# The residual's weight and bias after the first norm: from GpSimd to VectorE, in quarters

### What is the reference?

```python
x = layer_norm(ALPHA * x + mix, ln1_g[l], ln1_b[l])
up = x @ ffn_w_up[l]
gate = causal_dwconv(x @ ffn_w_gate[l], ffn_conv_w[l], ffn_conv_b[l])
f = (jax.nn.gelu(gate, approximate=True) * up) @ ffn_w_down[l]
x = layer_norm(ALPHA * x + f, ln2_g[l], ln2_b[l])
```

### What does the change do?

GpSimd's four operations on `res` are taken out. VectorE does the same arithmetic in the first four iterations of the first feed-forward half, a quarter of the columns (512) for both row tiles in each iteration, as one multiplication and one addition on 128x(2x512) elements. They stand between its weight splits of that iteration. The loop body becomes a function, and the first half's loop is cut in two, of four and two iterations. `res_made` counts to 8 instead of 4.

```diff
                 if half == 0:
-                    sp.wait_ge(res_made, 2 * TOK)
+                    sp.wait_ge(res_made, 8)
...
-            pool.wait_ge(ln_loaded, 32)
-            pool.wait_ge(ln_turned, 8)
-            for t in range(TOK):
-                nc.gpsimd.tensor_tensor(res[:, t, :], res[:, t, :], ln_gb[:, 0, :], ALU.mult).then_inc(res_made, 1)
-                pool.wait_ge(res_made, 2 * t + 1)
-                nc.gpsimd.tensor_tensor(res[:, t, :], res[:, t, :], ln_gb[:, 1, :], ALU.add).then_inc(res_made, 1)
...
+            def residual_affine(i):
+                cols = ds(i * 512, 512)
+                part = res[:, :, cols]
+                dve.wait_ge(ln_loaded, 32)
+                dve.wait_ge(ln_turned, 8)
+                nc.vector.tensor_tensor(part, part, ln_gb[:, 0:1, cols].broadcast_to([P, TOK, 512]), ALU.mult).then_inc(res_made, 1)
+                dve.wait_ge(res_made, i * 2 + 1)
+                nc.vector.tensor_tensor(part, part, ln_gb[:, 1:2, cols].broadcast_to([P, TOK, 512]), ALU.add).then_inc(res_made, 1)
...
+            def gated(half, i, affine):
...
-                    refill(i, 16, base, range(8, 16), SLIM)
+                refill(i, 16, base, range(8, 12), SLIM)
+                if affine:
+                    residual_affine(i)
+                refill(i, 16, base, range(12, 16), SLIM)
...
             for half in range(2):
-                with dve.Fori(0, 6) as i:
...
+                if half == 0:
+                    with dve.Fori(0, 4) as i:
+                        gated(0, i, True)
+                    with dve.Fori(4, 6) as i:
+                        gated(0, i, False)
+                else:
+                    with dve.Fori(0, 6) as i:
+                        gated(1, i, False)
...
-                    dve.wait_ge(res_made, 2 * TOK)
+                    dve.wait_ge(res_made, 8)
```

More of the change, by code:

```diff
@@ L1164, in _ @@
                 refill(0, 0, UNITS["out"], LN_REFILLS[m], SLIM)
-            for half in range(2):
-                name = f"ff{half}"
-                with dve.Fori(0, 6) as i:
[L1169 to L1184, removed]
-                    refill(i, 16, base, range(8, 16), SLIM)
[L1187 to L1195, removed]
@@ new lines, in gated @@
+            def gated(half, i, affine):
+                name = f"ff{half}"
+                base = UNITS[name]
+                refill(i, 16, base, range(2, 8), SLIM)
+                dve.wait_ge(unit_used, i * 16 + (base + 8))
+                for k in range(3):
+                    if k:
+                        dve.wait_ge(ff_conv, i * 11 + (66 * half + 4 * k))
+                    for c in range(4):
+                        src = acc_of(name, 0)[c // 2][:, c % 2 * T:c % 2 * T + T - k]
+                        tap = column(i, 4, PAR_FW + 2 * FT_HALF * (2 - k) + FT_HALF * half + c)
+                        if k == 0:
+                            done = nc.vector.tensor_scalar(gate_c[:, c, :], src, tap,
+                                                           column(i, 4, PAR_FB + FT_HALF * half + c), ALU.mult, ALU.add)
+                        else:
+                            done = nc.vector.scalar_tensor_tensor(gate_c[:, c, k:T], src, tap, gate_c[:, c, k:T], ALU.mult, ALU.add)
+                        done.then_inc(acc_free if k == 2 and c == 3 else ff_conv, 1)
+                refill(i, 16, base, range(8, 12), SLIM)
+                if affine:
+                    residual_affine(i)
+                refill(i, 16, base, range(12, 16), SLIM)
+                dve.wait_ge(unit_used, i * 16 + (base + 16))
+                dve.wait_ge(ff_gelu, i + (6 * half + 1))
+                for b in range(2):
+                    nc.vector.tensor_tensor(f_raw[:, 2 * b:2 * b + 2, :], acc_of(name, 1)[b][:, :].rearrange("p (k t) -> p k t", k=2),
+                                            gate_c[:, 2 * b:2 * b + 2, :], ALU.mult).then_inc(acc_free if b else ff_prod, 1)
+                dve.wait_ge(ff_hi, i + (6 * half + 1))
+                nc.vector.tensor_tensor(f_t[:, ds(i * 4, 4), 1, :], f_raw[:, :, :],
+                                        f_t[:, ds(i * 4, 4), 0, :].bitcast(F32), ALU.subtract).then_inc(ff_lo, 1)
+                refill(i, 16, base, range(16, 18), SLIM)
@@ L1196, in _ @@
+            for half in range(2):
+                if half == 0:
[3 more added lines that the diff above has]
+                        gated(0, i, False)
+                else:
+                    with dve.Fori(0, 6) as i:
+                        gated(1, i, False)
                 name = f"down{half}"
                 if half == 0:
-                    dve.wait_ge(res_made, 2 * TOK)
+                    dve.wait_ge(res_made, 8)
```

### Where does the old version spend its time?

How to read it: one execution, slowest core, us unless ns; L and a number is a source line. 1 busy time by engine, 2 the same in 40 slices (tenths; PEclk the granted TensorE clock), 3 DMA queues, 4 the chain that set the end, 5 groups by cost and what they waited for, 6 DMA issues and landing times.

```text
span 1756.6 us, 32091 instructions
## 1 busy us (share of the span) xinstructions
PE 1717.6 (98%) x13020; PEld 1636.3 (93%) x13020; DVE 1033.9 (59%) x1182; ACT 844.4 (48%) x1027; POOL 51.1 (3%) x34
## 2 busy tenths in 40 slices
PE   7999999999999999999998999999999999999996
PEld 7999999999999999999877999999889999999885
DVE  5696695444455656556558555556454565656556
ACT  5567566444446656644335444444333444444332
POOL 0000000000000000000003000000000000000002
PEclk9999999999999999999998999999999999999998
DMA  8464453566544343456744555566555555555551
GB/s 295 141 209 158 150 198 128 193 215 199 185 149 168 119 169 131 156 192 218 261 144 144 183 179 187 191 218 200 192 191 186 186 191 190 179 182 190 192 192 72
DMA packets 157141, 317.14 MB, mean 181 GB/s; under 512 B 6008, under 2 KB 11800, under 8 KB 156312
## 3 DMA queue, kind: packets, MB, share of 16 engines
q1 hardware_dynamic: 157080, 316.28, 54.3%
HBM read 314.16 MB, written 2.10 MB: 180 GB/s over the span
## 4 chain that ended last, share of the span: by engine, by line
PE 94%; DVE 4%; ACT 1%; issue 1%; DMA 0%; DVEq 0%; SPq 0%; ACTq 0%
PE bank L268 69%; PE bank L295 20%; PE bank L491 2%; DVE w_lo L246 1%; PE bank L561 1%; PE bank L548 1%; PE bank L280 1%; DVE act_t L1162 1%; ACT s_buf L794 1%; PE bank L539 0%; DVE s_buf L1035 0%; DVE res L1223 0%; DMA x_tok<-in_x_dram 0%; DVE res L1219 0%; DVE smax L1039 0%
## 5 line engine op out<-in xcount | busy, mean ns | idle before, releaser
L268 PE MATMUL bank<-act_t,w_hi 128*128 128x256 f32 x5952 | 1065.6, 281 | 16.0 <-DVE act_t L1162 10.9
L246 DVE TENSOR_TENSOR w_lo<-raw,w_hi 128x1024 fp32r<-128x1024 f32 (+1 forms) x552 | 703.5, 1287 | 619.8 <-ACT w_hi L239 619.7
L239 ACT ACTIVATE w_hi<-raw 128x1024 fp32r<-128x1024 f32 (+1 forms) x552 | 600.2, 1095 | 763.7 <-PE bank L268 559.0
L268 PEld LDWEIGHTS bank<-act_t,w_hi 128*128 128x128 f32 x5952 | 914.3, 189 | 20.8 <-issue 16.6
L268 PE MATMUL bank<-act_t,w_lo 128*128 128x256 f32 x2976 | 834.5, 280 | 0.0
L268 PEld LDWEIGHTS bank<-act_t,w_lo 128*128 128x128 f32 x2976 | 561.3, 189 | 0.0
L295 PE MATMUL bank<-w_hi,f_t 128*128 128x512 f32 x768 | 238.6, 392 | 0.0
L295 PEld LDWEIGHTS bank<-w_hi,f_t 128*128 128x128 f32 x768 | 144.2, 188 | 32.0
L295 PE MATMUL bank<-w_lo,f_t 128*128 128x512 f32 x384 | 150.2, 391 | 0.0
L268 PE MATMUL bank<-g_t,w_hi 128*128 128x256 f32 x640 | 108.9, 276 | 0.0
L268 PEld LDWEIGHTS bank<-g_t,w_hi 128*128 128x128 f32 x640 | 96.6, 188 | 0.0
(11 more groups left out here) (137 smaller groups left out, 960.3 us busy)
## 6 DMA issues: line engine op xcount, KB each, us to landing
raw<-in_w_in_dram SPq DMA_DIRECT2D x52, 1024.0 KB, 5.1
raw<-in_ffn_w_gate_dram SPq DMA_DIRECT2D x48, 1024.0 KB, 5.1
raw<-in_ffn_w_up_dram SPq DMA_DIRECT2D x48, 1024.0 KB, 5.1
raw<-in_ffn_w_down_dram SPq DMA_DIRECT2D x48, 1024.0 KB, 5.1
raw<-in_w_in_dram SPq DMA_DIRECT2D x32, 1280.0 KB, 5.9
raw<-in_w_rnn_proj_dram SPq DMA_DIRECT2D x16, 1280.0 KB, 6.1
raw<-in_w_attn_proj_dram SPq DMA_DIRECT2D x16, 1024.0 KB, 5.2
raw<-in_w_out_dram SPq DMA_DIRECT2D x16, 1024.0 KB, 5.1
```

The source lines that it names most:

```text
L239: nc.scalar.activation(w_hi[:, slot, 0:size], raw[:, chunk, half:half + size], ACT.Copy)\
L246: nc.vector.tensor_tensor(w_lo[:, slot, 0:size], raw[:, chunk, half:half + size], w_hi[:, slot, 0:size].bitcast(F32), ALU.subtract).then_i ...
L268: last = nc.tensor.matmul(dst, w[:, slot, at_ % size:at_ % size + P], moving[:, kt, part, :], start=(kt == 0 and n == 0 and c % 2 == 0), s ...
```

### How long did it take before?

| what | value |
|---|---|
| median of 3 runs | 1757.09 us (1756.31 to 1758.62) |
| the profiled execution's own time | 1758.42 us |
| its span in the profile | 1756.6 us |
| TensorE (PE) busy | 1717.6 us, 98% |
| VectorE (DVE) busy | 1033.9 us, 59% |
| ScalarE (ACT) busy | 844.4 us, 48% |
| GpSimd (POOL) busy | 51.1 us, 3% |

### What was expected?

The prediction took TensorE to bound the kernel, busy for 98% of the span. A gain of 14.2 us, less 0.3 us allowed for the clock and nothing for the new VectorE work, gave 1743.2 us, range 1741.8 to 1746.6.

### Faster or slower?

The kernel now needs 0.73% less time.

The changed kernel took 1746.01 us (median of 4 runs, 1743.62 to 1746.61) beside 1757.86 us of the kernel before: ratio 0.9927, 95% interval 0.9909 to 0.9945. The forecast was 1743.2 us, 1741.8 to 1746.6.

The account below looks back on a forecast made before the run.

Parts of the forecast that it names:

- one pair of times, 5.04 us beside 0.68: After the first norm: VectorE's first low part takes 5.04 us beside GpSimd's product, 0.68 us when GpSimd is silent.
- the whole gain: After the first norm: removing four GpSimd operations, each holding back one VectorE operation, gains 14.2 us, all on the path.
- The sum, 14.2 us: After the first norm: TensorE's third unit starts near 927.3 instead of 941.5 us, its first two taking 2.8 us each.
- ScalarE's step of 2.5 us a pair: First units after the norm: ScalarE's turned blocks, 2.5 us a pair, keep ahead of TensorE's 2.8 us a unit.
- the eight new VectorE operations cost nothing: Four loop iterations: 1.22 us each, 2.4 us per iteration, where VectorE idled 2.09 us; 0.3 us delay taken up, price nothing.
- The doubt about the clock: TensorE's first unit after some 2 us idle: one unit at half clock costs 2.4 us; 0.3 us allowed on average.
- the 13.9 us forecast: Whole kernel: the 14.2 us gain after the first norm, less the 0.3 us allowed for the clock.
- The way to end slower: Before TensorE's first units: 9.8 us new VectorE work plus 4.7 us half clock, 14.5 lost against 14.2, 1757.4 us; slower 0.01.

### Why was the prediction right, and where it was off?

The main cause, shown: GpSimd's scaling stood right after the norm, at the one moment when TensorE has nothing ahead that it can run and waits for ScalarE's and VectorE's splits, and each of its four operations shut VectorE's two-input operations out for its whole length. From the start of the second turning of the normed residual to the first product of the down projection the kernel took 289.7 us before and 276.1 us after, in both traces of the changed kernel: 13.6 us, and the median fell by 11.9 us (1757.86 to 1746.01), ratio 0.9927.

- **That GpSimd held VectorE back was forecast from one pair of times, 5.04 us beside 0.68, and is right.** With the change in place and GpSimd multiplying a scratch tile that nobody reads, four VectorE operations took 4.1 to 4.6 us again and this stretch rose to 285.9 us: it isn't the data. With GpSimd filling the same tile with zeros, VectorE's splits kept 0.69 and 1.22 us, and the stretch was 277.3 us: a GpSimd operation that only writes holds nothing, one that reads does. The Trainium skill says this in "SBUF — State Buffer", section "Who interferes with whom": a VectorE instruction with two SBUF inputs contends with a GpSimd instruction that reads SBUF, not with one that only writes it, and the loser blocks for the whole instruction. The traces agree on both halves: 5.04 us instead of 0.69 beside a GpSimd product, and 0.69 us beside a fill.

- **The forecast put the whole gain down to taking GpSimd's operations away; most of it is the place.** With GpSimd's same four operations merely put off, one in each of four feed-forward iterations, the stretch was 278.8 us: 10.9 of the 13.6 us came back although a weight split was still held to 5.66 us. With VectorE doing the scaling, but at the old place, it was 286.5 us: only 3.2. Ahead of the first units VectorE's time is on the path, whoever takes it: its own 9.8 us of work there put TensorE's first product off by 8.3 us. In the loop the weights made ahead cover a hold behind one GpSimd operation of 4.75 us but for 0.7 us.

- **The sum, 14.2 us, was 0.6 us too large.** It let TensorE's first unit start with the end of ScalarE's second pair of turned blocks; the first product came 0.4 us later. It also took ScalarE's step of 2.5 us a pair to keep ahead of TensorE's 2.8 us a unit. That holds for six units. The weights of the seventh come late, because ScalarE splits none between its last three pairs and then loads a table for 1.28 us. In both traces of the change the seventh unit started 21.6 us after the second turning began: in one TensorE ran its units in 2.72 us each and waited 0.56 us there, in the other it took 2.83 us each and hardly waited. Before the change it was 35.3 us, 13.7 more. So ScalarE's part now sets the time in this place; a shorter one was not tried.

- **That the eight new VectorE operations cost nothing stands, in the trace.** They take 1.22 us each, TensorE has no wait behind them up to the down projection, and an iteration of the feed-forward loop takes 45.2 us with them and without them. They delay the next weight split by 0.7 us rather than the 0.3 forecast, and the weights made ahead take that up. With the scaling left out the stretch wasn't shorter (277.5 us, with 3.5 us at half clock in it). The medians, 1743.07 without and 1746.01 and 1747.38 us with it, scatter too much to exclude a small price.

- **The doubt about the clock was real, and cost less and came more often than forecast.** The forecast feared 2.4 us for a first unit at half clock and allowed 0.3 us on average. After the idle 2.4 us ahead of the first unit TensorE's granted clock stayed at 1.00 in both traces of the change and in the one with GpSimd's work put off. It fell to 0.50 (1.2 GHz) for some 3.5 us in the runs without the scaling and with the fills, whose stretches are 1.4 and 1.2 us longer: 0.5 us on average over the five. Before, both first units ran at half clock too, some 5.5 us each, and it cost nothing: VectorE's held splits set when the third could start, and TensorE still waited 0.62 us for it.

- **The time itself, 1743.2 us, came out 2.8 us low.** Its starting point gives 0.8 us: it took 1757.09 us for the kernel before, whose median beside the result was 1757.86. The stretch gives 0.3 us (13.6 against the 13.9 us forecast). The rest lies elsewhere and isn't the change's. From the first product of the down projection to the end every trace takes 549.2 us; but in the profiled execution of the result the recurrent projection, 400 us ahead of the change, took 112.9 us where the one before took 108.6, and the first 40 us ran at full clock, 2.6 us earlier by the projection's start; the same program run again took 108.6 us there. 13.6 - 4.3 + 2.6 = 11.9, against 11.8 us between the two spans (1756.6 and 1744.8). For the unprofiled runs behind the medians this can't be traced.

- **The way to end slower, all the new work ahead of TensorE and both first units at half clock, didn't come.** Its mechanism was real only when VectorE did the scaling at the old place: there TensorE's first product came 8.3 us later and its first unit ran at half clock, and the kernel took 1756.84 us, still no slower than the kernel before beside it (1761.17 us).

### What carries over to other kernels?

An "idle" GpSimd is no free engine while VectorE runs two-input operations: look at VectorE's durations while GpSimd works, since a hold shows as busy time (5.04 us for an operation of 0.69). Work that isn't urgent belongs where the bottleneck has work made ahead; here moving it there gave 10.9 of 13.6 us, and changing the engine alone 3.2. Compare two executions over a stretch with the same events at both ends, because differences of 4 us elsewhere can hide or feign an effect of this size.

### What did the runs show of the hardware that wasn't expected?

Before the change, GpSimd and VectorE took turns, an operation each. VectorE's operation ended 0.5 to 1.1 us after GpSimd's, and the next of GpSimd's, started meanwhile, took that much longer. The first took 4.51 us, and the others:

```profile
924.45 4.90 POOL L444 TENSOR_TENSOR res<-res,ln_gb 128x2048 f32<-128x2048 f32 x1
929.31 5.49 POOL L442 TENSOR_TENSOR res<-res,ln_gb 128x2048 f32<-128x2048 f32 x1
934.88 4.89 POOL L444 TENSOR_TENSOR res<-res,ln_gb 128x2048 f32<-128x2048 f32 x1
```

So 4.4 to 4.5 us of each was its own.

Two executions of one program ran the 960 products of the recurrent projection in 108.6 and 112.9 us (276 and 281 ns each) at a granted clock of 1.00 in both. The same two paces stand inside one execution: in the trace of the result the projection ran at the slower one, the first six units after the norm at the faster (2.72 us for 24 products) and the later ones at the slower (2.83 us). What sets this stays open.

TensorE's clock before the change stood at 0.50 while it ran its first two units and went to 1.00 between them, while it idled: the level changed behind the work, so that neither unit had the full clock.
